# One 512-column group for the 4-tile MLP stage, and three moved pieces of the sample group, in a two-layer decoder trunk

### Which function is being tuned?

```python
def mixer_block(h, hist_b, hist_c, ...):          # h = rmsnorm(x, norm1_g)
    za_u, za_v, zb_a, zb_g, zc_b, zc_c, zc_x = split(h @ w_in)      # 1024 -> 2304
    u, v = gelu(za_u), layernorm(gelu(za_v), a_ln_g, a_ln_b)
    ya = u * spatial_fn(v, ws_tril, a_bias)
    glu = zb_a * sigmoid(zb_g)
    xb = concatenate([hist_b, glu], axis=1)
    yb = silu(layernorm(causal_dwconv(xb, b_conv_w) + b_conv_b))    # 31 taps
    cx = zc_c * zc_x
    xc = concatenate([hist_c, cx], axis=1)
    yc = zc_b * causal_dwconv(xc, c_conv_w)                         # 3 taps
    y = concatenate([ya, yb, yc], -1) @ w_out
    return y, xb[:, -30:], xc[:, -2:], v          # states: also outputs; v of the sample rows too

for l in range(2):                                # prompt and sample rows alike
    x = x + mixer_block(rmsnorm(x, norm1_g[l]), ...)[0]
    h2 = rmsnorm(x, norm2_g[l])
    x = x + square(relu(h2 @ w_ff1[l])) @ w_ff2[l]                  # 1024 -> 4096 -> 1024
y = rmsnorm(x, norm_f_g)
```

### Which lines change?

There are four edits. The 4-tile stage gets one group of four tiles, so an f1 matmul has 512 columns and the stage 32 f1 units in place of 64; the buffer between Relu and Square is then cut as two of 512 columns instead of three of 384. In a sample group, TensorE runs the MLP units of position D before the transposes of the sample states, and ScalarE copies those transposes out after its part of D (`states_out`). The prompt's two state transposes write two halves of one bank, without the wait between them. VectorE computes the `v` output of the sample rows (`vout`) after the mix and position A1 instead of within `vnorm`, and its store is issued after A1.

```diff
 def groups1(k):
-    return [(0, n)] if n <= 2 else [(0, (n + 1) // 2), ((n + 1) // 2, n // 2)]
+    return [(0, n)] if n in (2, 4) else [(0, (n + 1) // 2), ((n + 1) // 2, n // 2)]
+def rl_depth(k):
+    return (2, 512) if NTF[k] == 4 else (3, 384)
...
+        def rl(k, u):
+            n, w = rl_depth(k)
+            return rlt[:, u % n * w:(u % n + 1) * w]
...
 # sync engine
-                for pos in ("N2", "A5", "A6", "A7", "A8"):
+                for pos in ("N2", "A5", "A6", "A7", "A8", "A9", "B", "N1", "A1"):
                     units(units_at(m, pos))
                 if isamp(m):
                     sp.wait_ge(S.d_vo, 3 * (ly(m) + 1))
                     sp.dma_start(out=vs_o[ly(m), :, :], in_=gv[:, 1, :]).then_inc(S.ovs, 16)
-                for pos in ("A9", "B", "N1", "A1", "A2"):
-                    units(units_at(m, pos))
+                units(units_at(m, "A2"))
...
 # tensor engine, prompt_states
                 ins.then_inc(S.p_sp8, 1)
-                pe.wait_ge(S.a_sp8, 2 * l + 1)
                 for c in range(2):
-                    ins = pe.transpose(ps[4][0:2, c * 128:(c + 1) * 128], CX[:, c, 256:258], ident[:])
+                    ins = pe.transpose(ps[4][0:2, 256 + c * 128:384 + c * 128], CX[:, c, 256:258], ident[:])
...
 # tensor engine, main loop
                 wo(m)
+                units(units_at(m, "D"))
                 if isamp(m):
                     states(m)
-                units(units_at(m, "D"))
...
 # scalar engine, prompt_states
-                act.wait_ge(S.p_sp8, 2 * l + 1)
+                act.wait_ge(S.p_sp8, 2 * l + 2)
                 act.activation(out=xnf[0:30, 0:256], in_=ps[4][0:30, 0:256], func=AF.Copy, scale=0.5).then_inc(S.a_sp8, 1)
-                act.wait_ge(S.p_sp8, 2 * l + 2)
-                act.activation(out=xnf[0:2, 256:512], in_=ps[4][0:2, 0:256], func=AF.Copy).then_inc(S.a_sp8, 1)
+                act.activation(out=xnf[0:2, 256:512], in_=ps[4][0:2, 256:512], func=AF.Copy).then_inc(S.a_sp8, 1)
...
 # scalar engine: the copies out of the state transposes leave states(m)
+            def states_out(m):
+                n = NSS * ly(m)
                 for s4 in range(4):
                     act.wait_ge(S.p_st, n + s4 + 1)
...
 # scalar engine, f1
-                    act.wait_ge(S.a_f, u - 2)
+                    act.wait_ge(S.a_f, max(u - rl_depth(k)[0] + 1, b1(k)))
...
-                act.activation(out=rl[u % 3][:, :n], in_=ps[u % 2][:, :n], func=AF.Relu).then_inc(S.a_rl, 1)
+                act.activation(out=rl(k, u)[:, :n], in_=ps[u % 2][:, :n], func=AF.Relu).then_inc(S.a_rl, 1)
...
 # scalar engine, main loop
                 units(units_at(m, "D"))
+                if isamp(m):
+                    states_out(m)
                 n2s(m)
...
 # vector engine: the three operations of the v output leave vnorm(m)
+            def vout(m):
+                l = ly(m)
+                x = XM[m % 2][:, 1, :]
+                dve.tensor_scalar(out=gv[:, 1, :], in0=gv[:, 0, :], scalar1=vst[:, 0, 6:7], scalar2=vst[:, 0, 9:10],
+                                  op0=ALU.subtract, op1=ALU.mult).then_inc(S.d_vo, 1)
...
+                dve.tensor_tensor(out=gv[:, 1, :], in0=gv[:, 1, :], in1=x[:, 0:512], op=ALU.mult).then_inc(S.d_vo, 1)
...
+                dve.tensor_tensor(out=gv[:, 1, :], in0=gv[:, 1, :], in1=x[:, 512:1024], op=ALU.add).then_inc(S.d_vo, 1)
...
 # vector engine, main loop
                 ya(m, 1)
-                for pos in ("A1", "A2"):
-                    units(units_at(m, pos), m)
-                    even(m, pos)
+                units(units_at(m, "A1"), m)
+                even(m, "A1")
+                if isamp(m):
+                    vout(m)
+                units(units_at(m, "A2"), m)
+                even(m, "A2")
```

More of the change, by code:

```diff
@@ L336, in build_nc @@
         ps = [es.enter_context(nc.psum_tensor("ps%d" % i, [128, 512], F32)) for i in range(8)]
-        rl = [rlt[:, i * 384:(i + 1) * 384] for i in range(3)]
         junk = rlt[:, 0:D]
@@ L1192, in prompt_states @@
                 act.wait_ge(S.p_nt, NC(qn1(min(m + 1, NM - 1)) + 1))
-                act.wait_ge(S.p_sp8, 2 * l + 1)
+                act.wait_ge(S.p_sp8, 2 * l + 2)
                 act.activation(out=xnf[0:30, 0:256], in_=ps[4][0:30, 0:256], func=AF.Copy, scale=0.5).then_inc(S.a_sp8, 1)
-                act.wait_ge(S.p_sp8, 2 * l + 2)
-                act.activation(out=xnf[0:2, 256:512], in_=ps[4][0:2, 0:256], func=AF.Copy).then_inc(S.a_sp8, 1)
+                act.activation(out=xnf[0:2, 256:512], in_=ps[4][0:2, 256:512], func=AF.Copy).then_inc(S.a_sp8, 1)
             def states(m):
-                n = NSS * ly(m)
                 act.wait_ge(S.p_yb, 2 * (m + 1))
@@ L1248, in square @@
                 act.wait_ge(S.a_rl, u + 1)
-                act.activation(out=aT[:, hc, t0 * 128:(t0 + n_t) * 128], in_=rl[u % 3][:, :128 * n_t], func=AF.Square).then_inc(S.a_f, 1)
+                act.activation(out=aT[:, hc, t0 * 128:(t0 + n_t) * 128], in_=rl(k, u)[:, :128 * n_t], func=AF.Square).then_inc(S.a_f, 1)
             def final_sq(k, t):
@@ L1456, in vnorm @@
                                       op0=ALU.subtract, op1=ALU.mult).then_inc(S.d_vn, 1)
[L1457 to L1466, removed]
+            def vout(m):
[3 more added lines that the diff above has]
+                                  op0=ALU.subtract, op1=ALU.mult).then_inc(S.d_vo, 1)
+                dve.wait_ge(S.lnl, 32 * (l + 1))
+                dve.wait_ge(S.d_vo, 3 * l + 1)
+                dve.tensor_tensor(out=gv[:, 1, :], in0=gv[:, 1, :], in1=x[:, 0:512], op=ALU.mult).then_inc(S.d_vo, 1)
+                dve.wait_ge(S.d_vo, 3 * l + 2)
+                dve.tensor_tensor(out=gv[:, 1, :], in0=gv[:, 1, :], in1=x[:, 512:1024], op=ALU.add).then_inc(S.d_vo, 1)
             def yc(m):
```

### What did one profiled run look like?

One profiled execution on the slowest core, in us unless ns is written; L12 is line 12 of the kernel. 1 busy time (PEld: TensorE's weight loads), 2 busy tenths in 40 slices (PEclk: granted clock), 3 DMA queues, 4 the chain that ended last, 5 costly groups with the idle time before them and its releaser, 6 DMA issues.

```text
span 1549.6 us, 29684 instructions; the slowest of 8 cores (1529.2 to 1549.6 us)
## 1 busy us (share of the span) xinstructions
PE 1459.0 (94%) x9434; PEld 885.9 (57%) x9434; DVE 981.5 (63%) x2124; ACT 633.3 (41%) x1316; POOL 287.6 (19%) x432
## 2 busy tenths in 40 slices
PE   5688989999999999799999999999998999989997
PEld 4455656567665655456656665656555555545554
DVE  3885768688784754656778675767666764643213
ACT  2232425345443533434435434425336244444343
POOL 5212211121111122211211111111112111112111
PEclk9677889999999999999999999999999999999999
DMA  9978889966797679999755598555567665579982
GB/s 170 187 125 124 165 138 222 174 95 135 126 223 131 124 107 164 172 215 227 146 92 127 103 213 177 114 82 124 82 150 194 119 124 83 105 149 213 141 128 77
DMA packets 168345, 223.33 MB, mean 144 GB/s; under 512 B 7070, under 2 KB 141442, under 8 KB 168194
## 3 DMA queue, kind: packets, MB, share of 16 engines
q0 software_dynamic: 135232, 131.09, 58.7%
q1 hardware_dynamic: 32962, 90.34, 18.2%
HBM read 309.68 MB, written 42.80 MB: 227 GB/s over the span
## 4 chain that ended last, share of the span: by engine, by line
PE 79%; DVE 7%; issue 6%; DMA 4%; ACT 2%; POOL 1%; DVEq 0%; ACTq 0%; POOLq 0%; SPq 0%
PE ps L1016 28%; PE ps L1001 26%; PE ps L727 11%; PE ps L930 8%; PE ps L781 3%; DMA Win<-w_in 2%; DVE acc L1349 2%; PE ps L836 1%; DVE xn L1362 1%; DMA hd<-uv 1%; DVE XF L1557 1%; PE ps L914 1%; DMA XM<-xin 0%; DVE th L1445 0%; ACT rlt L1259 0%
## 5 line engine op out<-in xcount | busy, mean ns | idle before, releaser
L1001 PE MATMUL ps<-h2T,W 128*128 128x384 bf16 (+1 forms) x3328 | 511.0, 309 | 6.8 <-ACT rlt L1234 6.7
L1016 PE MATMUL ps<-W,aT 128*128 128x512 bf16 x2176 | 498.7, 384 | 7.1 <-DVE XF L1557 5.8
L1001 PEld LDWEIGHTS ps<-h2T,W 128*128 128x128 bf16 x3328 | 325.1, 99 | 162.0 <-issue 15.8
L1349 DVE SCALAR_TENSOR_TENSOR acc<-G,cA,acc 128x256 f32<-128x256 f32 x960 | 402.6, 479 | 0.3
L1557 DVE TENSOR_TENSOR XF<-ps,XF 128x512 f32<-128x512 f32 x272 | 187.7, 690 | 289.6 <-PE ps L1016 289.0
L1016 PEld LDWEIGHTS ps<-W,aT 128*128 128x128 bf16 x2176 | 212.4, 99 | 251.7 <-issue 29.6
L1234 ACT ACTIVATE rlt<-ps 128x384 bf16<-128x384 f32 (+1 forms) x416 | 187.0, 450 | 367.1 <-PE ps L1001 365.2
L1717 POOL DMA_DIRECT2D W<-w_ff x224 | 171.0, 766 | 793.0 <-PE ps L1016 434.4
L727 PE MATMUL ps<-hT,Win 128*128 128x256 bf16 (+1 forms) x2016 | 239.3, 275 | 9.3 <-DMA Win<-w_in 4.6
L727 PEld LDWEIGHTS ps<-hT,Win 128*128 128x128 bf16 x2016 | 193.3, 100 | 53.1 <-issue 14.7
L1249 ACT ACTIVATE aT<-rlt 128x384 bf16<-128x384 bf16 (+1 forms) x416 | 194.8, 475 | 0.0
(11 more groups left out here) (125 smaller groups left out, 730.3 us busy)
## 6 DMA issues: line engine op xcount, KB each, us to landing
W<-w_ff POOLq DMA_DIRECT2D x224, 512.0 KB, 8.9
XF<-xm SPq DMA_DIRECT2D x32, 512.0 KB, 12.4
xm<-XM SPq DMA_DIRECT2D x15, 1024.0 KB, 4.5
xf<-XF SPq DMA_DIRECT2D x17, 512.0 KB, 8.9
y<-XF SPq DMA_DIRECT2D x17, 512.0 KB, 2.7
XM<-xin SPq DMA_DIRECT2D x8, 1024.0 KB, 9.7
XM<-xf SPq DMA_DIRECT2D x8, 1024.0 KB, 9.0
hd<-uv SPq DMA_DIRECT2D x11, 512.0 KB, 8.4
```

Source lines behind the costliest of these rows:

```text
L1001: ins = pe.matmul(ps[u % 2][:, 0:n], lhsT=W[uh][:, c, hc % 4 * 128:(hc % 4 + 1) * 128], rhs=h2T[:, t0:t0 + n_t, c, :], start=(c == 0), sto ...
L1016: ins = pe.matmul(ps[2 + u % 2][:], lhsT=aT[:, c, t * 128:(t + 1) * 128], rhs=W[2 + half][:, c, :], start=(c == 0), stop=(c == 7))
L1349: ins = dve.scalar_tensor_tensor(out=dst, in0=src, scalar=bcw(l, k, c), in1=dst, op0=ALU.mult, op1=ALU.add)
```

### How long did it take before?

| what | value |
|---|---|
| time, median of 3 runs | 1545.47 us (1544.66 to 1546.53) |
| the profiled execution's own time | 1551.22 us |
| its span on the slowest core | 1549.6 us |
| spans of the 8 cores | 1529.2 to 1549.6 us |
| TensorE busy | 1459.0 us (94%) |
| VectorE / ScalarE / GpSimd busy | 981.5 / 633.3 / 287.6 us |
| chain that ended last | PE 79%, DVE 7%, issue 6%, DMA 4%, ACT 2% |

### What did the forecast say?

The prediction took TensorE, busy 94% of the span, to bound the kernel. Its gains of 0.8 + 1 + 2 + 2 + 2.5 = 8.3 us, rounded to 8, gave 1537.5 us, between 1531 and 1545.

### What happened to the run time?

The edit cost 2.0% of the run time.

The change makes the kernel slower: the median of six runs is 1579.39 us, and the ratio to the kernel before, run beside it, is 1.0202 (95% interval 1.0183 to 1.0221). The ratios in this text compare undisturbed runs alone, while a median is over all runs. The profiled execution took 1577.63 us.

What follows compares the result with a forecast made beforehand.

Steps and rivals of the forecast that it cites:

- The wide group is worth little: 4-tile stage: one 512-column matmul costs 216 ns against 219 for two narrow ones; 0.8 us gained over 256 pairs.
- the even spread: 4-tile stage: its units, spread by number, now weigh alike; 1 us more gained.
- The strongest way to slower: 4-tile stage: wide Relu and Square before each block's first f2, some 3 us a block, near 1550 us; slower: 0.08.
- 2 us from the v output: Layer 0's sample group: TensorE's 3.62 us wait for an add shrinks by some 1.7 us, slow matmuls by perhaps 0.5.
- 2 from the prompt states: Prompt states' second transpose, both layers: its wait for ScalarE, 2.7 us in both layers, goes; 2 us counted.
- 2.5 from the sample states: Sample states, both layers: D's units cover the 3.7 us wait for ScalarE's gather; 2.5 us counted, copies queueing in layer 0.
- The change is worth the idle time of TensorE that it removes: Whole kernel: TensorE, busy 94% of the span and 79% of the chain, bounds it; removed idle time is the gain.

### Why was the prediction wrong?

**The main cause.** The kernel took 1.0202 of the time before because the wide stage starves the convolution. VectorE spreads the 62 taps (multiply-adds) of a mixer group's convolution by doing 3 behind each f1 unit and 1 behind each f2 unit of the MLP; the wide group halves the f1 units of the 4-tile stage from 64 to 32 and leaves the taps per unit alone, so 10, 27 and 19 taps pile up in groups 3, 4 and 5, in front of the transposes that TensorE does next. It waited 23.5 us for them there (0.7 us before), up to 12.2 us at once, and 16 matmuls behind that wait took 4.55 us against 3.63 before it. With the wide group alone the kernel took 1.0192 of the time before, and with narrow groups and as good as the same number of taps withheld (62 against 56) it took 1.0144.

**"The wide group is worth little: 0.8 us, and 1 us for the even spread."** This is the step that failed. The matmul arithmetic was right, 216 ns a column group either way, and it was beside the point. The prediction took a unit for TensorE work, "they now weigh alike", and did not ask what other engines count by units. The term was 1.8 us of gain; the stretch that holds the stage, from the output projection of group 2 to that of group 6, went from 277.9 to 306.8 us, a loss of 28.9 us. With 6 taps behind each f1 unit of the stage, 17.1 us of it came back. Some 12 us did not, and with 7 taps a unit, none left over, still 10.6 us stayed: the wide unit has a cost of its own. With 7 taps it is all waits, the matmuls being as fast as before: above all TensorE waits for the norm (10.4 us, 4.8 before) and for the Square (3.0 us, none before). That the norm is late because it stands behind longer runs of taps on VectorE is likely and not shown.

**"The strongest way to slower: one wide Square before the first f2, 3 us a block."** The right stage and the wrong mechanism. TensorE waited 4.0 us for the Square in four waits of the stage, 1 us a block, and not 12. The trace of before gave little hint of the taps, 2.6 us of waits for them in the whole span; the loop on VectorE that hands them out could have been read.

**"2 us from the v output, 2 from the prompt states, 2.5 from the sample states."** These terms held in layer 0 and were too small in layer 1. With the three moves alone, the stretch from group 7 to 8 was 3.7 us shorter, where the v output and a prompt transpose had been priced at 3. The v output gave its 2 us (the slow matmuls behind it took 2.66 us where a row of eight now takes 1.89, so the 1.73 in the prediction was a little low). It was not all of the wait of 3.62 us, though: ahead of the v output VectorE had itself waited 3.87 us for a store, and with the moves alone five of eight cores still waited for the add, up to 3.1 us; in the changed kernel the store landed sooner, and the wait is gone on every core. The stretch from group 16 to the end was 6.4 us shorter, where a prompt transpose and the gather come to 2 to 3 us. The transpose gave its 1.4 us. The other 5.0 us lie behind the output projection of group 17: there the gather's wait of 1.7 us went, and TensorE's busy time fell from 164.3 to 160.9 us while its granted clock rose from 0.97 to 0.98. So the larger part was matmuls that no longer run at the lower level behind a wait, which the prediction had not counted there. The gather's gain in layer 0 lies within the turn of the layers.

**"The change is worth the idle time of TensorE that it removes."** This premise failed at the turn of the layers. With the moves alone the time was 0.9998 of before (0.998 to 1.0017), because the stretch from group 8 to 9 grew by 11.3 us: TensorE waited 3.9 to 17.4 us by core for the weights of an f1 unit there, where it had waited 4.1 us at most. It came some 5 us sooner to that unit, and the load landed 9 us later than before, though it was issued 5 us sooner: it took 46.3 us instead of 33.8 (medians of the eight cores). The queue brings the projection weights and output weights of layer 1 there, and between 600 and 740 us of the trace before the DMA engines were full:

```profile
DMA  9999999999999999999999999999999999899981
...
q0 software_dynamic: 15872, 15.21, 78.0%
q1 hardware_dynamic: 4543, 12.43, 29.1%
```

The two queues' packets took 78.0 and 29.1% of the engines' time (packets, MB, share). A wait of 4 us or less there meant that the transfers fitted just barely, not that they had room. With the moves and without the reload of layer 1's output weights, layer 0's being used again, no core waited there, and the kernel took 0.989 of the time before (0.9853 to 0.9927). With the moves, what is issued at the turn starts some 5 us sooner, on engines that are still full of the projection weights; that this is why the load landed later is likely and was not tested. In the changed kernel the moves gave 10.8 us (4.7 and 6.1) and the turn took 14.2, and what the wide group cost was left as the loss.

### What carries over to other kernels?

Where one engine's work is spread by counting another's units, a change of the unit's size is a change of that spread: before widening a unit, look for every loop that steps by it, and scale what hangs on it. An engine that nobody waits for may be kept so by just such an interleaving, which the profile shows as no wait at all. And when idle time is taken out of a stretch, ask whether its transfers still fit into what is left: full DMA engines with hardly a wait are a second bound just under the first.

### What did the runs show of the hardware?

The time that a transfer takes at the turn depends more on what else is moving than on its size. A W load of 512 KB lands 8.9 us after its issue in the median of the kernel before, but in the changed kernel GpSimd issued the pair that was waited for from 678.71 us on, and f1 began on it at 735.81 us:

```profile
678.71 1.58 POOL L1733 DMA_DIRECT2D W<-w_ff  x2 [6.77 <-PE ps L1008]
```

```profile
735.81 4.17 PE L1008 MATMUL ps<-h2T,W 128*128 128x384 bf16 x16 [21.02 <-DMA W<-w_ff]
```

In those 57 us the weights of layer 1 that GpSimd had issued before were still under way, and SyncE's queue stored and loaded the tiles of the MLP stages. DMA queues after, 640 to 680 us, then 695 to 735 us (packets, MB, share of 16 engines):

```profile
q0 software_dynamic: 5699, 5.13, 95.7%
q1 hardware_dynamic: 1357, 2.13, 17.7%
...
q1 hardware_dynamic: 1875, 6.83, 59.9%
q0 software_dynamic: 2286, 2.72, 47.0%
```

GpSimd's queue q0 moved 5.13 MB in the first 40 us and 2.72 MB in the second, when SyncE's q1 moved 6.83 MB. The Trainium skill ("DMA: Bandwidth & Descriptors", section on queues, rings and completion order) says that each DMA engine takes turns between the queues that have work for it; the fall of q0 agrees with that, and no run here shows the turn-taking itself. The kernel before has the same fall at its turn, 4.31 MB in 30 us and then 2.89 MB in 37 us beside 5.76 MB of q1, and there no core waited more than 4.1 us for W.

TensorE's clock fell with the waits. Stretch between the output projections of groups 3 and 4 on core 3 (us, busy us and instructions of PE, PEld, DVE, ACT and POOL, granted clock, DMA share, GB/s), before:

```profile
280.70:350.40 69.70, 65.95 (x476) 43.66 (x475) 52.86 (x115) 27.50 (x60) 12.95 (x18) 1.00 0.76 128
```

and after:

```profile
278.30:356.80 78.50, 64.55 (x387) 35.78 (x386) 54.56 (x119) 25.10 (x42) 12.66 (x17) 0.93 0.63 106
```

The granted clock fell from 1.00 to 0.93 of 2.4 GHz with the 12.2 us wait in the stretch, so some of its matmuls ran at the lower level of 1.2 GHz. What that cost is read from the whole stretch from group 2 to 6, which holds the same work in both kernels: 268.5 us busy before, 272.9 after, so some 4 of the 28.9 us are slower matmuls and not the waits themselves.
